# Second q rows of the even head pairs in raw weight slots, and another step order in the last projection tile before an attention

## The diff under test

The second q rows of the even pairs go into the raw slots, `w_parts[:, :, 0]`, instead of `wl`. SyncE asks for those of pair 0 as soon as both raw slots have been split, ahead of the first q rows. The last tile of the fourth projection takes its contraction steps in the order 4, 0, 1, 2, 3, 5, 6, 7, and the first q rows are asked for after one step of it instead of after five. The rows of ones are written by two memsets: one for the raw slots before the last tile has been used, one for `wh` after it. The scores of pair 1 wait for the second. The weight tiles of the output projection, which are loaded into the raw slots, wait for the scores of pair 2.

```diff
@@ -349,7 +349,7 @@
-        a_q2 = [wl, wh]
+        a_q2 = [w_parts[:, :, 0], wh]
@@ -669,11 +669,13 @@
             fa_load_k(0)
             fa_load_v(0)
-            sp.wait_ge(h_left, 4 + 1)
+            for s in range(2):
+                sp.wait_ge(w_split[s], W0["w_out"][s] + 1)
+            fa_load_q2(0)
+            sp.wait_ge(h_left, 1)
             fa_load_q1(0)
             for s in range(2):
                 sp.wait_ge(w_used[s], W0["w_out"][s] + 1)
-            fa_load_q2(0)
             for s in range(2):
                 sp.wait_ge(stored[s], 16 * (Z0["vb"][s] + 2) + 16)
             fa_load_q2(1)
@@ -686,6 +688,7 @@
                 fa_load_v(j)
+            sp.wait_ge(fa.scored, 2 * QB * 3)
             weight_tiles(sp, "w_out", w_out[0], 0, 8)
@@ -883,9 +886,12 @@
             for s in range(2):
+                pool.wait_ge(w_split[s], W0["w_out"][s] + 1)
+            pool.memset(w_parts[DH:DH + 2, :, 0].bitcast(F32), 1.0).then_inc(zeroed, 1)
+            for s in range(2):
                 pool.wait_ge(w_used[s], W0["w_out"][s] + 1)
-            pool.memset(w_parts[DH:DH + 2, :, 1:3].bitcast(F32), 1.0).then_inc(zeroed, 1)
-            pool.wait_ge(zeroed, 9)
+            pool.memset(w_parts[DH:DH + 2, :, 1].bitcast(F32), 1.0).then_inc(zeroed, 1)
+            pool.wait_ge(zeroed, 10)
@@ -1050,7 +1056,7 @@
-        def project_leaving(pe, name, tiles, segs):
+        def project_leaving(pe, name, tiles, segs, steps=range(KT)):
@@ -1059,12 +1065,12 @@
-            for k in range(KT):
+            for n, k in enumerate(steps):
                 wk = slice(k * P, (k + 1) * P)
                 for c0, w, p0 in segs:
                     last = product(pe, acc[1][:, p0:p0 + w], wh[:, 1, wk], wl[:, 1, wk],
-                                   hh[:, k, c0:c0 + w], hl[:, k, c0:c0 + w], k == 0, k == KT - 1)
-                last.then_inc(*((h_left, 1) if k < KT - 1 else (w_used[1], 1)))
+                                   hh[:, k, c0:c0 + w], hl[:, k, c0:c0 + w], n == 0, n == KT - 1)
+                last.then_inc(*((h_left, 1) if n < KT - 1 else (w_used[1], 1)))
@@ -1333,7 +1339,7 @@
-            project_leaving(pe, "vb", 4, LATENT_SEGS)
+            project_leaving(pe, "vb", 4, LATENT_SEGS, (4, 0, 1, 2, 3, 5, 6, 7))
@@ -1349,6 +1355,8 @@
+                if u == 2 * QB:
+                    pe.wait_ge(zeroed, 10)
                 q2 = a_q2[j % 2][0:DH + 2, a, i * P:(i + 1) * P]
```

## What the kernel has to compute

```python
h = rms_norm(x, norm_mix_g[l])            # x: 1024 tokens x 1024
z = h @ w_in[l]
u_a, v_a = gelu(z[..., :512]), gelu(z[..., 512:1024])
q_b, k_b, v_b = ...                       # 8 heads of 64 each, from z
f_logit = z[..., o:o + 8] + f_bias[l]
out_a = spatial_gating(u_a, v_a, ...)
# attention, 8 heads, blocks of 128 queries, causal
c = cumsum(log_sigmoid(f_logit), axis=1)
s = einsum('bhtd,bshd->bhts', q, k) * scale + c[..., :, None] - c[:, :, None, :]
out_b = einsum('bhts,bshd->bthd', softmax(where(kpos <= qpos, s, -inf)), v)
x = x + concatenate([out_a, out_b], axis=-1) @ w_out[l]
```

## Baseline

| | before |
|---|---|
| median of 3 runs | 3115.39 us |
| lowest, highest | 3112.72, 3116.2 us |
| profiled execution | 3111.97 us |
| its span | 3109.9 us |
| TensorE (PE) busy | 2925.6 us, 94% of the span |
| VectorE (DVE), ScalarE (ACT), GpSimd (POOL) busy | 55%, 32%, 33% |
| mean granted TensorE clock | 0.977 of full |

### Its profile

The page is one execution under the profiler, slowest core; times in us unless marked ns, Lnnn a source line. Parts: engine busy times, 40 slices in busy tenths (PEclk is TensorE's granted clock), DMA queues, the critical chain, the costliest instruction groups (busy, mean ns, idle before and its releaser), DMA issues. The chain is left out here.

```text
span 3109.9 us, 43898 instructions
## 1 busy us (share of the span) xinstructions
PE 2925.6 (94%) x16484; PEld 2416.8 (78%) x16484; DVE 1695.6 (55%) x2479; ACT 984.9 (32%) x1741; POOL 1028.4 (33%) x642
## 2 busy tenths in 40 slices
PE   7989999999999999899999989888889899999998
PEld 6778787788888888778878878878788677777776
DVE  5733353754554554555566348778743652077743
ACT  4021461311111111221101127677730201177731
POOL 3333213644445544422222212223243332211231
PEclk9999999999999999999999999999999899999998
DMA  5544521111111111023345321212011132431111
GB/s 198 168 148 134 130 62 48 55 54 47 47 40 42 52 54 40 21 88 118 118 161 174 110 108 43 94 61 78 34 36 41 48 135 81 128 105 47 28 42 68
DMA packets 214184, 255.72 MB, mean 82 GB/s; under 512 B 9402, under 2 KB 182783, under 8 KB 214031
## 3 DMA queue, kind: packets, MB, share of 16 engines
q1 hardware_dynamic: 198450, 190.20, 20.3%
q10 hardware_dynamic: 15584, 63.51, 5.2%
HBM read 188.08 MB, written 65.60 MB: 82 GB/s over the span
## 5 line engine op out<-in xcount | busy, mean ns | idle before, releaser
L1039 PE MATMUL ps<-hh,w_parts 128*128 128x512 f32 (+2 forms) x2560 | 998.3, 390 | 40.8 <-POOL w_parts L816 22.3
L1040 PE MATMUL ps<-hl,w_parts 128*128 128x512 f32 (+2 forms) x2560 | 983.5, 384 | 0.0
L1041 PE MATMUL ps<-hh,w_parts 128*128 128x512 f32 (+2 forms) x2560 | 981.1, 383 | 0.0
L814 POOL TENSOR_TENSOR w_parts<-w_raw,zero 128x1024 fp32r<-128x1024 f32 x140 | 292.1, 2086 | 984.4 <-PE ps L1041 756.4
L1039 PEld LDWEIGHTS ps<-hh,w_parts 128*128 128x128 f32 x2560 | 488.3, 191 | 151.0 <-issue 32.7
L1040 PEld LDWEIGHTS ps<-hl,w_parts 128*128 128x128 f32 x2560 | 489.9, 191 | 104.3 <-issue 5.7
L1041 PEld LDWEIGHTS ps<-hh,w_parts 128*128 128x128 f32 x2560 | 488.9, 191 | 98.8
L816 POOL TENSOR_TENSOR w_parts<-w_raw,w_parts 128x1024 fp32r<-128x1024 f32 x140 | 340.0, 2429 | 11.0
L1980 ACT ACTIVATE f_y<-f_z,convv 128x1024 f32<-128x1024 f32 x44 | 54.8, 1245 | 516.6 <-DVE f_z L2550 516.4
L2550 DVE TENSOR_TENSOR f_z<-ps,f_rs 128x1024 f32<-128x1024 f32 x44 | 53.8, 1224 | 184.4 <-PE ps L1041 184.3
L2752 DVE TENSOR_SCALAR_CACHE_REDUCE b_s<-ps 128x640 f32<-128x640 f32 (+1 forms) x128 | 100.0, 781 | 96.4 <-PE ps L1613 96.3
(11 more groups left out here) (355 smaller groups left out, 4799.6 us busy)
## 6 DMA issues: line engine op xcount, KB each, us to landing
w_mod_sb<-in_w_mod SPq DMA_DIRECT2D x16, 1536.0 KB, 7.0
w_raw<-in_w_up SPq DMA_DIRECT2D x44, 512.0 KB, 3.8
w_raw<-in_a_w_in SPq DMA_DIRECT2D x32, 512.0 KB, 4.3
d_raw<-in_w_down SPq DMA_DIRECT2D x22, 512.0 KB, 4.1
w_raw<-in_w_in SPq DMA_DIRECT2D x20, 512.0 KB, 5.0
za_parts<-z_hi ACTq DMA_DIRECT2D x16, 640.0 KB, 3.0
za_parts<-z_lo ACTq DMA_DIRECT2D x16, 640.0 KB, 4.1
d_even<-za_parts SPq DMA_DIRECT2D x16, 640.0 KB, 6.9
```

The source lines that it names most:

```text
L814: pool.tensor_tensor(wh[:, s], w_raw[:, s], zero[:].broadcast_to([P, KT * P]), ALU.add).then_inc(w_high[s], 1)
L1039: pe.matmul(out_, w_hi, x_hi, start=start, stop=False)
L1040: pe.matmul(out_, w_hi, x_lo, start=False, stop=False)
L1041: return pe.matmul(out_, w_lo, x_hi, start=False, stop=stop)
```

## A guess before measuring

The prediction took TensorE to bound the kernel around the change, with a 5.04 us wait for the second q rows. It summed 3.8 + 1.0 + 2.0 = 6.8 us to a forecast of 3108.6 us, range 3105.0 to 3112.5.

## Measured

About level: a run takes 0.19% less time than it did.

| | before | after |
|---|---|---|
| median of 12 runs each | 3115.26 us | 3108.82 us |
| lowest, highest | 3112.72, 3122.71 | 3102.41, 3120.52 |
| ratio, 95% interval | 1 | 0.9981, 0.9973 to 0.9988 |
| span of the profiled execution | 3109.9 us | 3100.4 us |
| mean granted clock | 0.977 | 0.979 |

The kernel became 0.19% faster; the ratio is 5.9 us, its interval 3.7 to 8.4 us. Single executions of either kernel lie several us apart, up to 18 us among the twelve after the change, so the two profiled spans, 9.5 us apart, aren't the size of the change. What the change did is read from a stretch that it touches, between two marks that both kernels have: the start of ScalarE's evacuation of the last tile of the fourth projection (its copy of the tile's sums out of the accumulators), and the start of GpSimd's first split of an output weight tile, at the end of the attention.

What follows compares the result with a forecast made beforehand.

Steps and rivals of the forecast that it cites:

- The wait of 5.04 us falls to what the evacuation leaves: At the start of the attention, scores start at about 329.1 us instead of 332.91, once ScalarE's last evacuation ends: 3.8 us.
- The clock then stays at 2.4 GHz: At the start of the attention, so short a pause might leave TensorE's clock at 2.4 GHz, where it was 0.50 before.
- A further 1.0 us until TensorE has v turned and copied: Early in the attention, the copy of turned v ends near 332.8 us instead of 337.6, making the gain there 4.8 us.
- 2.0 us from the rest of the low stretch: From the copy of v to the clock's return, 5.4 us at half speed: 2 of a possible 2.7 us gained.
- The later fetch of the output weights costs nothing: The fetch now waits for the third pair's scores; the weights are wanted some 30 us later, so nothing was counted.
- The change could come out slower through a new wait at the output projection: Later fetch or moved loads come too late and TensorE stands again at the output projection: about 3122 us; slower had 0.05.
- The other miss that was named: At the start of the attention the clock falls anyway, leaving 3.8 us and 3111.6 us; called the more likely miss.
- The three terms: At the start of the attention: 3.8 us from earlier scores, 1.0 until v is copied, 2.0 from the rest at half speed.

## Looking back

### Why the prediction was right

The kernel got 6.4 us faster by the medians, 3115.26 to 3108.82 us (ratio 0.9981, 0.9973 to 0.9988). Between the start of ScalarE's last evacuation of the projection and GpSimd's first split of the output weights the trace shows 6.66 us less, 134.76 us before and 128.10 after. **The main cause is that TensorE no longer stands for 5.04 us at the start of the attention, waiting for rows that were asked for too late, and that its granted clock, without this pause, doesn't fall to 0.50 (1.2 GHz) for 10 us.** With only the pause filled by idle matmuls and the loads as late as before, that stretch took 131.53 us, 3.23 us less than before, although the scores started 0.38 us later: for this wait, that is the least that the clock cost. The other 131.53 - 128.10 = 3.43 us come with scores that start 4.27 us earlier than in that kernel. The gain is complete 16 us behind the start of the evacuation, where the clock has just come back in the kernel before, and stays at 6.65 or 6.66 us through the rest of the attention.

Point by point, with times counted from the start of that evacuation:

- *The wait of 5.04 us falls to what the evacuation leaves, scores at 1.2 us, 3.8 us gained.* It was so: 1.12 us instead of 5.01, 3.89 us gained. The load that the trace names, the second q rows, was indeed the one that came last, and ScalarE's evacuation of 1.02 us was next.
- *The clock then stays at 2.4 GHz.* It did: 1.00 in every microsecond after the change, where it was 0.50 from 333 to 343 us before. The matmuls put into the wait show that it was the pause, and not the attention's small matmuls, that let it fall. The Trainium skill, "TensorE: Matmul & The Clock Gate", section "HAM oscillation — how this bites in real kernels", describes that a long enough wait for a DMA puts the engine back to the low clock, so that the work behind it starts slow. The traces here agree that long pauses cost the clock: it went to 0.50 with pauses of 5.04, 3.88 and 3.03 us and stayed at 1.00 with pauses of 1.16 us. They don't agree that the work always starts slow: behind the pauses of 3.88 and 3.03 us it started at 1.00, and the clock fell 1.2 and 1.9 us later.
- *A further 1.0 us until TensorE has v turned and copied; the gain there is limited by ScalarE's table load.* Measured 1.25 us: TensorE went on at 9.83 us before (337.73) and 4.69 after. The table load did hold the exponentials back: it ended at 335.27 us and the first of them began at 335.28. The Trainium skill, "ScalarE: Activation LUTs", section "What ACT_TABLE_LOAD costs", has about 1283 ns for the load itself; the trace agrees with 1.28 us. But there is a second bound beside it, which the prediction didn't name. Both halves of v may be copied only when the last tile of z has been stored, and VectorE stood 0.82 us for that store before its copy, which began at 336.18 us and ended at 336.87; ScalarE's, behind the exponentials, ran from 336.17 to 336.77. TensorE went on at 336.97. So a shorter table load alone would not have brought v sooner here. That two bounds fell within 0.1 us of each other was luck for this term.
- *2.0 us from the rest of the low stretch, as the chain through maximum, exponential and copy leaves gaps.* Measured 6.66 - 3.89 - 1.25 = 1.52 us, a quarter less; this is the term that was sized worst. The gaps were there: after the change TensorE was busy only 0.86 and 0.75 us in the two microseconds from 338 to 340.
- *The later fetch of the output weights costs nothing.* Its first issue moved from 402.05 to 425.12 us, and the split that reads it begins at 460.38 us without a wait for it.
- *The change could come out slower through a new wait at the output projection.* None appeared. The other miss that was named, that the clock falls in spite of the short pause, didn't happen either; a pause of 1.16 us left it at 1.00, and no run has a pause between that and 3.0 us at this place.

The three terms were off by +0.09, +0.25 and -0.48 us, so that the sum of 6.8 us met the 6.66 us of the trace partly because they cancel. That 3108.6 us was forecast and the median was 3108.82 is closer than these times can tell: the interval of the change alone is 4.7 us wide. And the forecast gave its largest chance, 0.52, to a gain of over 0.2%; the 0.19% of the ratio lies just on the other side, within 0.2%, which had 0.43.

What the prediction took as given and didn't price is that all three moves are needed together: the second q rows in raw slots, the first q rows after one step of the tile, and a memset of ones ahead of it. With the new step order alone nothing was gained (134.81 us against 134.76 in the stretch, whole kernel 1.0005, 0.9995 to 1.0015). With the raw slots and their early memset but the old step order it was 1.78 us (whole kernel 0.9990, 0.9979 to 1.0001), and with both loads early but the ones written behind the tile 2.46 us. Whatever is left late sets the start: second q rows at 5.0 us, rows of ones at 3.8, first q rows at 3.0, and each of these pauses still costs the clock. The 6.66 us are paid only when the last of them has gone.

Left open: in which order the parts are counted decides how much is the clock's; 3.23 us holds for the wait as it was. And why the low spell lasted 6.8 us behind the pause of 3.88 us, but 10.2 us behind those of 3.03 and 5.04, no run shows. The profiled executions are 9.5 us apart: the one after the change was 4.38 us behind at the start of the stretch, 2.28 us ahead at its end, and won the other 7.2 us later, in code that the change doesn't touch. From 2280 to 2460 us, for example, the kernel before took 180 us at a mean clock of 0.91, and the same work took about 177 us at 0.93 in the other. Such differences between executions are no part of the change.

### What to carry to other kernels

List everything that a stage's first matmul waits for, with the time at which each is ready (here evacuation 1.0, first q rows 3.0, ones 3.6, second q rows 5.0 us), and move all of them ahead of the evacuation or none: with one of them left late, 0 to 2.5 us of the 6.7 were gained. Pauses of TensorE of 3.0, 3.9 and 5.0 us cost 1.5 to 3.0 us here beyond the start that they delayed (2.46 us gained instead of 6.66 for a start 2.72 us later, 1.78 for one 1.86 us later, none for one 3.89 us later), since half clock behind them came on top. Where loads can't come earlier, idle matmuls in the wait gave back 3.2 us of it. A change of a few us is measured between two marks of the trace on both sides of it, since single executions of the whole kernel differ by more.

### What the runs showed of the hardware

- In the four kernels whose clock fell here, it fell 4.9 to 5.1 us after TensorE had stopped, and not because the engine started again. In the kernel before the two fell together (332.9 us); with the raw slots and the old step order TensorE had been back at work for 2 us (330.84 us) when it fell (332.8), and it then stayed low for 10.2 us although TensorE was busy in all but about 1 us of that. Whether it is 5 us elsewhere no run shows.
- A memset of two partitions took its time by the row's length: 3.50 us for 2x4096 elements on GpSimd, 1.80 us for 2x2048. Behind the tile, the long one alone was enough to hold TensorE for 3.88 us.
- With the queues empty, 0.5 MB asked for at 328.08 us moved no data before about 329.4, and together with a store of 0.5 MB issued at 329.24 it had passed by about 333.4 us; the load was no earlier for the empty queues (scores 5.06 us behind the start of the evacuation, against 5.01 with 1 MB of other loads just ahead of it).
